# A fourth slot in the weight ring and the third gram buffer in dead columns, in a hybrid decoder block on eight cores

## Chip, cores and metric

One Trainium2 chip, eight cores, one program on all of them. The cores exchange nothing: each computes 128 of the 1024 tokens of the output. The time is the device time of the slowest core in microseconds (us), so a change counts only by what it does to the core that is last.

## What is computed

The block has three sub-blocks, each added to the residual stream:

```python
h = rms_norm(x, norm_mix_g); z = h @ w_in
o_gla  = gla_mixer(z[..., :N_GLA_COLS], ...)       # gated linear attention, 4 heads
o_rwkv = rwkv7_mixer(z[..., N_GLA_COLS:], ...)     # RWKV-7, 8 heads of 64
x = x + concat([o_gla, o_rwkv]) @ w_out
x = x + memory_cross_attention(rms_norm(x), rms_norm(mem), wq_mem, wkv_mem, wo_mem)
x = x + swiglu_ffn(rms_norm(x), w_gate_up, w_down)  # D_FF = 2816
return rms_norm(x, norm_final_g)
```

Sizes: 1024 tokens, width 1024, 256 memory tokens, everything float32. The RWKV recurrence needs the state of all earlier tokens, so every core runs the two mixers over the tokens up to its own (padded with zeros to 1024), in 8 chunks of 128, and only the last chunk is its own.

## The kernel before

Three stages follow each other on every core, and a block barrier stands between them.

**Projection** (`project_gla`): 27 weight tiles of w_in times the tokens; the GLA mixer runs between them. Grams of RWKV chunk 0 are already made here.

**RWKV block** (`rwkv`): a loop over the 8 chunks, `core(c, prev, after, nxt)`, written out by hand for each engine. In `core(c)` the engines merge the inverse of chunk c, finish chunk c-1, make the grams of chunk c+1 and prepare the keys of chunk c+2. The grams of a chunk are written by VectorE (L1741) to `gm[c % 3]`, three buffers in turn; the 16x16 diagonal blocks of a gram go through `solve_blocks`: 8 small DMAs to HBM, one back, a solve on GpSimd, one DMA out and 8 back (L1867 to L1874), all issued by SyncE (SP). Beside this the keys and values of the memory tokens are computed (`Memory`): 8 column blocks, each in two halves, from the first 8 units of the weight ring. Before that the two 128-row tiles of the memory tokens lie in lent places: `gm[2]` and `abk2`.

**Tail** (`tail`): out projection, cross-attention, FFN and last norm of the core's 128 tokens. It takes 45 units of weights, 8 to 52. A unit is 128x2048 float32, 1 MB. ScalarE rounds a unit to `w_hi` (L2185), VectorE makes the rest `w_lo` (L2268), and TensorE multiplies: 8 matmuls with `w_hi` (L2062, in the down projection L2146) and 4 with `w_lo` (L2065, L2151). `w_hi` and `w_lo` have SPLIT = 3 places each: unit n can be rounded when TensorE is done with unit n-3. Two units make a step: out0 is 8 and 9, out1 10 and 11, q0 12 and 13, q1 14 and 15.

All engines work in the order in which the program is written, and `rest_w(step)` and `round_w(step)` run ahead of their step:

```python
while split[0] <= min(last_unit[step] + SPLIT - 1, ring.n - 1):
```

So VectorE's `rest_w("out1")` makes the rest of units 8 to 13, and only behind it stands the addition `add("x1", ...)` (L2283), for which TensorE waits to turn the rows (L2075) for the norm and the q projection.

**The ring.** `Ring` has RING slots. `load(n)` waits until unit n-RING is freed; a unit is freed when VectorE has made its rest. In the RWKV block RING units are loaded first, right behind the memory tokens; two more after the solves of chunks 3, 5 and 7; the last two when VectorE is done with the last halves of the memory weights (units 6 and 7). In the tail three slots are added (MORE = 3): SP issues x, the gain row and then three units at once, and each further unit when a slot is free.

Of the kernel before, what the change touches and what calls it, by code (L numbers as in the profile page):

```python
# [25 lines left out]
P = 128  # L26
D = 1024
# [5 lines left out]
HALF = 512  # L33
NH = T // HALF
M = 256
# [8 lines left out]
RH, RN = 8, 64  # L44
RT = RH * RN // P
# [34 lines left out]


UNIT = 2048
RING = 3
FF_WIDTHS = [HALF] * (FF // HALF) + ([FF % HALF] if FF % HALF else [])
FF_GROUPS = len(FF_WIDTHS)

# [20 lines left out]
def tiles(nc, ctx, prefix, sems):  # L107

    def sb(name, shape, dtype=F32, side="left"):
        return ctx.enter_context(nc.sbuf_tensor(f"{prefix}_{name}", shape, dtype, side=side))  # L110

    def ps(name, shape):
        return ctx.enter_context(nc.psum_tensor(f"{prefix}_{name}", shape, F32))

    def sem(name):
        return sems.enter_context(nc.semaphore(f"{prefix}_{name}"))
    return sb, ps, sem
# [708 lines left out]
class Memory:  # L826
# [16 lines left out]
    def open(self, ctx, tok, squares, h, bank):  # L843

        sb, _, _ = tiles(self.nc, ctx, "mem_early", None)
        self.tok, self.squares, self.bank = tok, squares, bank
        self.h, self.h_hi, self.h_lo = h, sb("h_hi", [P, KD, M], F32R), sb("h_lo", [P, KD, M], F32R)
        self.w_hi, self.w_lo = sb("w_hi", [P, KD // 2, M], F32R), sb("w_lo", [P, KD // 2, M], F32R)
        self.total, self.root, self.rstd = (sb(n, [P, MC]) for n in ("total", "root", "rstd"))
        self.turned = bank[:, 4:6, :].rearrange("p b (f t) -> p (b f) t", t=P)  # L850
# [130 lines left out]
class RwkvTiles:  # L981
# [50 lines left out]
    def open(self, nc, ctx):  # L1032

        sb, _, _ = tiles(nc, ctx, "rwkv", None)
        self.abk2 = sb("abk2", [P, 3 * RH * RN])
        for n, name in enumerate("abk"):
            self.tok[name].append(self.abk2[:, n * RH * RN:(n + 1) * RH * RN])
        self.tok["v"] = [sb(f"tok_v{u}", [P, RH * RN])[:, :] for u in range(HELD)]
        self.gm += [sb(f"gm{u}", [P, RH, RN + P])[:, :, :] for u in (1, 2)]
        self.set_grams()  # L1040
        self.px = [sb(f"px{u}", [P, RH, RN]) for u in range(2)]
        self.nx.append(sb("nx1", [P, RH, RN])[:, :, :])
        self.qp = sb("qp", [P, 2, HALF])
        self.hu = sb("hu", [P, RH, RN])
        self.wt = sb("wt", [P, RT, P])
        self.state, self.entry = sb("state", [P, RT, RN]), sb("entry", [P, RT, RN])

    def flat(self, b):
# [592 lines left out]
def rwkv_gpsimd(nc, pool, k, t):  # L1641
    for c in range(1, NC):
        solve(nc, pool, t, c)
        merges(nc, pool, k, t, c)
# [217 lines left out]
def solve_blocks(sp, t, c, raw_blocks, solved_blocks):  # L1862

    flat = t.small[:, :, :].rearrange("p s t -> p (s t)")
    sp.wait_ge(t.gram_dve, at(GRAM_DVE, "gram3", c))
    for inverse, small in diagonal_blocks(t, c, raw_blocks):
        sp.dma_start(small, inverse).then_inc(t.spread, 16)  # L1867
    sp.wait_ge(t.spread, SPREAD * c + 16 * P // BLOCK)
    sp.dma_start(flat, raw_blocks[c]).then_inc(t.spread, 16)
    sp.wait_ge(t.gram_pool, at(GRAM_POOL, "solved", c))  # L1870
    sp.dma_start(solved_blocks[c], flat).then_inc(t.gathered, 16)
    sp.wait_ge(t.gathered, SPREAD * c + 16)
    for inverse, small in diagonal_blocks(t, c, solved_blocks):
        sp.dma_start(inverse, small).then_inc(t.gathered, 16)  # L1874


def rwkv(nc, k, t, z, memory, ring, raw_blocks, solved_blocks):

    with ExitStack() as ctx:
        t.open(nc, ctx)  # L1880
        lent = t.gm[2].rearrange("p h t -> p (h t)")[:, 0:D]
        memory.open(ctx, (lent, t.abk2[:, 0:D]), z["kv"][:, :, 0:M // 2], z["kv"][:, :, 0:M], t.bank)
        with nc.Block() as block:
            @block.sync
            def _(sp):
                memory.load(sp)
                ring.load(sp, 0, RING)
                units = RING
                for c in range(1, NC):
                    solve_blocks(sp, t, c, raw_blocks, solved_blocks)  # L1890
                    if c >= 3 and c % 2:
                        ring.load(sp, units, units + 2)
                        units += 2
                ring.load(sp, units, MEM_PIECES // 2 + RING)

            @block.tensor
            def _(pe):
                rwkv_tensor(nc, pe, k, t, memory)

            @block.scalar  # L1900
            def _(act):
                rwkv_scalar(nc, act, k, t, memory)

            @block.gpsimd
            def _(pool):
                rwkv_gpsimd(nc, pool, k, t)

            @block.vector
            def _(dve):
                rwkv_vector(nc, dve, k, t, memory)  # L1910


class Ring:
# [3 lines left out]
    def __init__(self, nc, ctx, sems, units):  # L1917
        self.units = units
        self.n = units.shape[0]
        self.sems, self.nc = sems, nc  # L1920
        self.slots = [ctx.enter_context(nc.sbuf_tensor(f"ring{r}", [P, UNIT], F32, side="right")) for r in range(RING)]
        self.landed = [sems.enter_context(nc.semaphore(f"ring_landed{r}")) for r in range(RING)]
        self.freed = {}
        self.wide_from = self.n

    def widen(self, ctx, first, slots):

        for r in range(RING, RING + slots):
            self.slots.append(ctx.enter_context(self.nc.sbuf_tensor(f"ring{r}", [P, UNIT], F32)))
# [429 lines left out]
def block_kernel(nc, x, mem, w_in, gla_wa2, rwkv_w2, rwkv_a2, rwkv_g2, units, consts, params, rows, out):  # L2359
# [10 lines left out]
    with keep:  # L2370
# [41 lines left out]
        with ExitStack() as mixers:  # L2412
            rz = hold(mixers, "z_rwkv", [P, 2 * RT + 1, T])
            z = dict(r=r, g_lo=g_lo, k=rz[:, 0:RT, :], v=rz[:, RT:2 * RT, :], lo=rz[:, 2 * RT:, :], kv=rz[:, 0:2 * RT, :])
            low = LowRank(nc, mixers, sems, rwkv_w2, rwkv_a2, rwkv_g2, k.row["rwkv_w0"])
            shared = Shared(hold(mixers, "shared", [P, sum(SHARED.values())]))
            banks = mixers.enter_context(nc.psum_tensor("banks", [P, 8, HALF], F32))
            t = RwkvTiles(nc, mixers, sems, z, low, shared, banks)
            with ExitStack() as gla_only:
                gz = shared("z_gla").rearrange("p (f t) -> p f t", t=T)  # L2420
                z.update(gla_k=gz[:, 0:GF, :], gla_v=gz[:, GF:GF + GH, :], gla_lo=gz[:, GF + GH:, :])
                z.update({n: shared(n).rearrange("p (f t) -> p f t", t=P) for n in ("gla_q", "gla_g")})
                rstd = hold(gla_only, "rstd", [P, T])
                project_gla(nc, k, sems, x, w_in, z, rstd, rz, gla_wa2, low, og[:, :, :],
                            shared, banks, t, *small_blocks)
            ring = Ring(nc, keep, sems, units)
            memory = Memory(nc, k, keep, sems, mem, ring)
            rwkv(nc, k, t, z, memory, ring, *small_blocks)
# [52 lines left out]
```

## Time and profile before

| | |
|---|---|
| median of 3 runs | 788.61 us (786.31 to 796.02) |
| the profiled execution | 789.12 us |
| its slowest core (2), first to last instruction | 787.4 us |
| spans of its eight cores | 763.6 to 787.4 us |
| TensorE busy on core 2 | 701.9 us (89%) |
| VectorE, ScalarE, GpSimd busy | 406.6, 352.1, 201.1 us |
| moved by DMA on core 2 | 81.00 MB |

The profiled execution's time is 1.7 us longer than the span of its slowest core, and 0.5 us above the median. All cores run the same program on the same amount of data, yet their spans differ by 24 us, at mean granted TensorE clocks of 0.908 to 0.934 of full speed. The RWKV block of core 2 begins at about 301 us and its tail at 608 us.

### The profile page before, as it was taken

The page shows a single profiled execution, that of the slowest core. Times are in us where ns is not written, and L with a number is a line of the kernel's source. Part 1 is how long each engine was busy: PE and PEld are TensorE (multiplying, and loading weights), DVE is VectorE, ACT ScalarE, POOL GpSimd, SP SyncE. Part 2 cuts the span into 40 slices and gives each one's busy share as a digit, 9 for nine tenths or more (in the row PEclk, how much of TensorE's full clock was granted, in tenths as well). Part 3 has the DMA queues.
Part 4 walks back from the last instruction along what each step waited for, and adds up shares of the span by engine and source line. Part 5 has one row for each costly group of instructions (what it writes and reads, how often), then busy time and mean ns, then how long its engine had stood idle before and what let it go on. Part 6 is the DMA issues. An engine that isn't in the chain of part 4 may idle for free. (4 is left out here: it accounts for less than half of the span.)

```text
span 787.4 us, 14177 instructions; the slowest of 8 cores (763.6 to 787.4 us)
## 1 busy us (share of the span) xinstructions
PE 701.9 (89%) x6016; PEld 590.3 (75%) x6016; DVE 406.6 (52%) x506; ACT 352.1 (45%) x500; POOL 201.1 (26%) x330
## 2 busy tenths in 40 slices
PE   2699999999999986989989898979995788899995
PEld 2588898877778774869778787878983566688884
DVE  1322220123376374665675676763215762689894
ACT  3715131123345344654645555523213562687773
POOL 2832322312114381605071633615000000000000
PEclk9697979999999997567999999999778898999998
DMA  6412111200102105000003003000312990689990
GB/s 198 177 68 84 54 55 53 76 32 27 54 27 74 41 7 218 9 8 12 5 11 117 8 9 117 9 8 12 111 55 56 337 381 27 214 268 333 357 378 27
DMA packets 34081, 81.00 MB, mean 103 GB/s; under 512 B 20433, under 2 KB 21474, under 8 KB 27234
## 3 DMA queue, kind: packets, MB, share of 16 engines
q1 hardware_dynamic: 34018, 80.09, 30.1%
q8 instruction: 48, 0.79, 0.4%
q14 instruction: 15, 0.12, 0.1%
HBM read 78.50 MB, written 1.57 MB: 102 GB/s over the span
## 5 line engine op out<-in xcount | busy, mean ns | idle before, releaser
L418 PE MATMUL banks<-proj_h_hi,proj_w_hi 128*128 128x512 f32 (+2 forms) x344 | 130.9, 380 | 2.8 <-DVE shared L704 2.8
L418 PE MATMUL banks<-proj_h_hi,proj_w_lo 128*128 128x512 f32 (+2 forms) x344 | 128.0, 372 | 0.0
L418 PE MATMUL banks<-proj_h_lo,proj_w_hi 128*128 128x512 f32 (+2 forms) x344 | 127.9, 372 | 0.0
L559 POOL TENSOR_TENSOR proj_w_lo<-proj_w,proj_w_hi 128x512 fp32r<-128x512 f32 x54 | 70.5, 1327 | 172.8 <-ACT proj_w_hi L442 172.6
L2268 DVE TENSOR_TENSOR tail_w_lo<-ring,tail_w_hi 128x2048 fp32r<-128x2048 f32 x45 | 102.4, 2289 | 23.2 <-ACT tail_w_hi L2185 23.1
L2185 ACT CAST tail_w_hi<-ring 128x2048 fp32r<-128x2048 f32 x45 | 85.6, 1911 | 28.2 <-PE tail_bank L2065 13.0
L442 ACT CAST proj_w_hi<-proj_w 128x512 fp32r<-128x512 f32 x54 | 30.8, 618 | 125.5 <-PE banks L418 125.5
L418 PEld LDWEIGHTS banks<-proj_h_hi,proj_w_hi 128*128 128x128 f32 x344 | 68.5, 199 | 15.2 <-DVE shared L704 3.2
L418 PEld LDWEIGHTS banks<-proj_h_hi,proj_w_lo 128*128 128x128 f32 x344 | 68.3, 199 | 10.8
L418 PEld LDWEIGHTS banks<-proj_h_lo,proj_w_hi 128*128 128x128 f32 x344 | 68.4, 199 | 10.2 <-issue 0.2
L1619 POOL TENSOR_TENSOR shared<-shared 64x14 f32<-64x14 f32 (+6 forms) x112 | 37.2, 332 | 149.3 <-DMA shared<-raw_blocks 141.2
L2062 PE MATMUL tail_bank<-tail_w_hi,tail_a_hi 128*128 128x512 f32 (+1 forms) x128 | 49.3, 390 | 9.7 <-ACT tail_w_hi L2185 7.5
L2062 PE MATMUL tail_bank<-tail_w_hi,tail_a_lo 128*128 128x512 f32 (+1 forms) x128 | 48.5, 384 | 0.0
L1622 POOL TENSOR_TENSOR shared<-shared 64x14 f32<-64x14 f32 (+6 forms) x112 | 40.4, 361 | 8.8
L725 DVE TENSOR_TENSOR shared<-banks,rstd 128x1024 f32<-128x1024 f32 x7 | 8.6, 1225 | 57.3 <-PE banks L418 57.3
L2062 PEld LDWEIGHTS tail_bank<-tail_w_hi,tail_a_hi 128*128 128x128 f32 x128 | 24.6, 192 | 17.0 <-issue 8.3
L1192 PE MATMUL banks<-consts,shared 128*128 128x128 f32 x96 | 17.9, 340 | 18.3 <-DVE shared L1730 15.9
L1637 POOL TENSOR_TENSOR shared<-shared,consts 128x256 f32<-128x256 f32 x32 | 33.3, 1069 | 0.0
L2065 PE MATMUL tail_bank<-tail_w_lo,tail_a_hi 128*128 128x512 f32 (+1 forms) x128 | 32.5, 379 | 0.0
L1192 PEld LDWEIGHTS banks<-consts,shared 128*128 128x128 f32 x96 | 13.1, 170 | 22.5 <-DVE shared L1730 18.1
L401 PE MATMUL banks<-consts,z_rwkv 128*128 128x128 f32 x64 | 12.5, 365 | 18.2 <-DMA z_rwkv<-in_x 15.3
L2062 PEld LDWEIGHTS tail_bank<-tail_w_hi,tail_a_lo 128*128 128x128 f32 x128 | 24.7, 193 | 4.4
(348 smaller groups left out, 1489.8 us busy)
## 6 DMA issues: line engine op xcount, KB each, us to landing
ring<-in_units SPq DMA_DIRECT2D x53, 1024.0 KB, 10.0
proj_w<-in_w_in SPq DMA_DIRECT2D x27, 512.0 KB, 3.3
z_rwkv<-in_x SPq DMA_DIRECT2D x8, 512.0 KB, 11.5
raw_blocks<-rwkv_gm SPq DMA_DIRECT2D x40, 8.0 KB, 1.6
rwkv_gm<-solved_blocks SPq DMA_DIRECT2D x40, 8.0 KB, 1.8
consts<-in_consts SPq DMA_DIRECT2D x1, 576.0 KB, 3.8
shared<-raw_blocks SPq DMA_DIRECT2D x8, 64.0 KB, 2.1
solved_blocks<-shared SPq DMA_DIRECT2D x8, 64.0 KB, 1.9
```

The lines of the kernel that those rows point to most:

```text
L401: mm = nc.tensor.transpose(turn_b[:, c % 2, f, :], tok[:, c, f * P:(f + 1) * P], k.const["ident"])
L418: mm = nc.tensor.matmul(bank[:, u, h, 0:width], a[:, u, kt, :], b[:, kt, cols], start=(kt == 0 and m == 0), stop=(kt == KD - 1 and m == 2))
L442: nc.scalar.copy(w_hi[:, n % 2, ks], w[:, n % RAW, ks]).then_inc(w_rounded, 1)
L559: nc.gpsimd.tensor_tensor(w_lo[:, n % 2, ks], w[:, n % RAW, ks], w_hi[:, n % 2, ks].bitcast(F32), ALU.subtract).then_inc(w_split, 1)
L1192: ins = nc.tensor.transpose(bank[:, n, f * P:(f + 1) * P], x[:, f, :], k.const["ident"])
L1619: tt(product, y[:, above, j:j + 1].to_broadcast(shape), y[:, j:j + 1, after].to_broadcast(shape), ALU.mult).then_inc(t.solving, 1)
L1622: tt(y[:, above, after], y[:, above, after], product, ALU.add).then_inc(t.solving, 1)
L1637: nc.gpsimd.tensor_tensor(t.merge[:, lv, HS[g], :], t.nmat[:, HS[g], :], masks(k.const[f"merge{width}"], 4), ALU.mult).then_inc(t.gram_poo ...
L2062: mm(bank[:, b, 0:width], a[i * per + kt], whi[:, kt, :], start=(i + kt == 0 and a is hi), stop=False)
L2065: ins = mm(bank[:, b, 0:width], hi[i * per + kt], wlo[:, kt, :], start=False, stop=(i == units - 1 and kt == per - 1))
L2185: copy(w_hi[:, (n - first_unit) % SPLIT, :], raw[:, 0, :]).then_inc(w_rounded, 1)
L2268: tt(w_lo[:, u, :], ring.unit(dve, n, UNIT)[:, 0, :], w_hi[:, u, :].bitcast(F32), ALU.subtract).then_inc(w_split, 1)
```

## The change

RING goes from 3 to 4. The room comes from the third gram buffer: `gm[2]` has no storage of its own any more but is columns 0 to 191 of the 8 feature tiles of keys and values, which hold chunks 0 and 1 and are read by then. The first memory tile was lent that buffer; it now gets `hu_wt`, one tensor in which `hu` and `wt` lie side by side.

```diff
-RING = 3
+RING = 4
...
-        self.gm += [sb(f"gm{u}", [P, RH, RN + P])[:, :, :] for u in (1, 2)]
+        self.gm += [sb("gm1", [P, RH, RN + P])[:, :, :], self.z["kv"][:, :, 0:RN + P]]
...
-        self.hu = sb("hu", [P, RH, RN])
-        self.wt = sb("wt", [P, RT, P])
+        self.hu_wt = sb("hu_wt", [P, 2 * HALF])
+        self.hu = self.hu_wt[:, 0:HALF].rearrange("p (h t) -> p h t", h=RH)
+        self.wt = self.hu_wt[:, HALF:].rearrange("p (f t) -> p f t", f=RT)
...
-        lent = t.gm[2].rearrange("p h t -> p (h t)")[:, 0:D]
-        memory.open(ctx, (lent, t.abk2[:, 0:D]), z["kv"][:, :, 0:M // 2], z["kv"][:, :, 0:M], t.bank)
+        memory.open(ctx, (t.hu_wt[:, :], t.abk2[:, 0:D]), z["kv"][:, :, 0:M // 2], z["kv"][:, :, 0:M], t.bank)
```

## Rows read from the trace of the kernel before

**Rows 1.** All cores: span and mean granted clock.

```profile
core 1: 786.9 us, clock 0.917
core 2: 787.4 us, clock 0.908
...
core 5: 785.5 us, clock 0.918
```

**Rows 2.** Core 2, chain that ended last: start us, length us, what.

```profile
609.99 14.11 DMA ring<-in_units
...
624.11 1.91 ACT tail_w_hi L2185
...
628.25 1.29 DVE tail_res L2283 x2
...
633.72 2.11 PE tail_bank L2062 x8
...
636.73 1.81 PE tail_bank L2062 x8
...
639.45 1.81 PE tail_bank L2062 x8
...
649.25 5.39 PE tail_bank L2102 x16
```

**Rows 3.** Core 2, ScalarE in order of time, with its waits.

```profile
618.72 1.91 ACT L2185 CAST tail_w_hi<-ring 128x2048 fp32r<-128x2048 f32 x1 [3.97 <-DMA ring<-in_units]
621.42 1.92 ACT L2185 CAST tail_w_hi<-ring 128x2048 fp32r<-128x2048 f32 x1 [0.79 <-DMA ring<-in_units]
```

**Rows 4.** Core 2, TensorE in order of time: the end of unit 10.

```profile
620.63 1.07 PE L2065 MATMUL tail_bank<-tail_w_lo,tail_a_hi 128*128 128x512 f32 x4
```

**Rows 5.** Core 4, chain that ended last, the same place of the tail.

```profile
609.47 1.93 ACT tail_w_hi L2185
...
613.62 1.29 DVE tail_res L2283 x2
...
618.38 2.11 PE tail_bank L2062 x8
```

**Rows 6.** Core 2, window: us, TensorE busy (x), granted clock, DMA share, GB/s.

```profile
629.60:631.60 2.00, 2.00 (x9) 0.50 0.99 348
```

**Rows 7.** Core 4, window at the same operations, same columns.

```profile
614.90:616.00 1.10, 1.04 (x9) 1.00 1.10 365
```

**Rows 8.** Core 1, ScalarE in order of time, with its wait.

```profile
622.18 1.91 ACT L2185 CAST tail_w_hi<-ring 128x2048 fp32r<-128x2048 f32 x1 [1.56 <-DMA ring<-in_units]
```

**Rows 9.** Core 1, chain that ended last.

```profile
629.28 1.29 DVE tail_res L2283 x2
...
650.48 3.71 PE tail_bank L2102 x16
```

**Rows 10.** Core 2, the SP queue: issue time, length, DMA, count.

```profile
302.14 2.16 SPq L1949 DMA_DIRECT2D ring<-in_units  x3
...
333.40 3.62 SPq L1874 DMA_DIRECT2D rwkv_gm<-solved_blocks  x8
...
575.44 19.65 SPq L1949 DMA_DIRECT2D ring<-in_units  x2
```

**Rows 11.** Core 2, TensorE in order of time: chunk 1's merge begins.

```profile
358.05 1.92 PE L1360 MATMUL banks<-rwkv_gm,shared 64*64 64x32 f32 x32
```

**Rows 12.** Core 2, the DMAs of L1874, from issue to landing.

```profile
DMA to landing us min/median/max: 1.6/1.8/4.1
```

**Rows 13.** Core 2, two lines: durations in ns, first and last start.

```profile
L885 DVE TENSOR_TENSOR z_rwkv<-banks,params x2: 1204/1214/1224, 330.2 to 336.2; 128x1024 f32<-128x1024 f32 x2
L725 DVE TENSOR_TENSOR shared<-banks,rstd x7: 1224/1225/1226, 50.6 to 149.1; 128x1024 f32<-128x1024 f32 x7
```

**Rows 14.** Core 5, chain that ended last.

```profile
607.28 15.69 DMA ring<-in_units
...
714.83 12.48 DMA ring<-in_units
```

## Prediction

> **What bounds the kernel now.** First the list of all cores: the time is that of the last core, and three of them end within 2 us, cores 2, 1 and 5 [rows 1]. So the change must be followed on all three. Then the chain of work that ended last on core 2. From 609.99 us it is followed back to the landing of a unit: three units are issued at once when the tail begins, and the third, unit 13, takes 14.11 us to land. ScalarE rounds it at 624.11 us, VectorE makes its rest, and only at 628.25 us comes the addition of the out projection [rows 2]. Nothing in that addition needs unit 13. It stands behind it, because VectorE works in program order and `rest_w("out1")` reaches two units past its step. After that point the chain of core 2 has no DMA in it up to its end: it is TensorE, with the short hand-overs of the norms and the attention. So the ring holds core 2 back at one place. ScalarE's timeline shows how late it is there: it waited for the landings of the first and the second of the three units too, and rounded them at 618.72 and 621.42 us [rows 3].
>
> **Reference for the same place without the wait.** On core 4 the unit was there when its place in `w_hi` came free. It was rounded at 609.47 us, the addition followed at 613.62 us, 4.15 us later, and the q projection at 618.38 us, 4.76 us after the addition [rows 5]. On core 2 the first of these steps takes 4.14 us, the second 5.47 us [rows 2].
>
> **The change, part by part.**
>
> Ring in the RWKV block. Before, unit n waits for unit n-3 to be freed, now for n-4; but at each of the hand-placed loads the first unit is one higher too. So after chunk 3's solve the loads wait for units 0 and 1 in both kernels, then 2 and 3, then 4 and 5, and the last pair for 6 and 7. Every issue keeps its moment and carries the next unit. The last pair, issued from 575.44 to 595.1 us [rows 10], was units 9 and 10 and becomes 10 and 11. Nothing is newly waited for, and no wait goes away. Only at the block's start is there one DMA more.
>
> That extra 1 MB lies on the SP queue between the first three units and the small DMAs of chunk 1's solve. It costs some 0.7 us of issue (2.16 us for three), and it can delay the small DMAs, which share the DMA engines with it, by the transfer of one unit: 2.7 us by the spacing of the two landings in [rows 3]. The cover is large. The 8 DMAs that bring chunk 1's solved blocks back are issued from 333.40 to 337.0 us [rows 10] and land at most 4.1 us later [rows 12], at 341.1 us; TensorE begins that chunk's merge at 358.05 us [rows 11]. 17 us are left, so I cost it at nothing. With the cover gone it would be about 3 us.
>
> Third gram buffer in the columns of keys and values. It is written in chunks 2 and 5 only, and read by the merges. VectorE, in the same order as before, has finished with the memory tiles there before it writes the gram of chunk 2, so no wait is added. What changes is the step between heads, from 768 B to 4 KB. The nearest rows: a 128x1024 product written to pieces 4 KB apart took 1.214 us, one written without gaps 1.225 us [rows 13]. I take nothing. `hu` and `wt` change place alone, and the first memory tile in them is read out before either is written. Nothing, too.
>
> Tail. It begins with units 8 to 11 landed or landing since 595 us, and the three issued at once are 12, 13 and 14 in place of 11, 12 and 13. The total at that moment is the same (x, the gain row, three units), so I give them the same landings: on core 2 12 is there at 618.7, 13 at 621.4 us. Unit 11 is no longer late, and 13, the one that matters, is the second and not the third. What is next late is its place in `w_hi`: TensorE must be through with unit 10, whose last matmuls run from 620.63 to 621.70 us [rows 4]. So it is rounded at 621.8 us, not at 624.11, and the addition comes 4.15 us later, at 625.9 in place of 628.25 us: **2.3 us**.
>
> Then the clock. On core 2 TensorE idled until the addition, and the eight transposes after it ran at a granted clock of 0.50, which is 1.2 GHz [rows 6]; on core 4, with a short pause, the same ones ran at 1.00, 2.4 GHz [rows 7]. That is most of why core 2 needs 5.47 us from the addition to the q projection and core 4 4.76. With the pause cut by 2.3 us I expect core 4's pace: **0.7 us**. Not certain, so the range runs from 0 to 0.7 here.
>
> From there on everything moves forward as a block. In the attention the score matmuls took 5.39 us on core 2 [rows 2] and 3.71 us on core 1 [rows 9], the same work at different clocks. Which one a core gets after a shift of 3 us I can't say: up to 1.7 us either way, zero in the sum.
>
> **Sum per core.** Core 2: 2.3 + 0.7 = 3.0, 787.4 becomes 784.4. Core 1: its second landing was at 622.18 us [rows 8], later than its `w_hi` place, so its addition comes at 622.18 + 4.15 = 626.3 in place of 629.28 us [rows 9]; 2.95 and 0.7 make 3.6, 786.9 becomes 783.3. Core 5 begins with the same late landing, 15.69 us [rows 14]; with the same 3 us it ends near 782.5. So core 2 stays last. 789.12 - 3.0 = 786.1 us for the profiled execution, which stood 0.5 us above the median: **785.6 us**.
>
> **Rivals.**
>
> A. The stream of weights sets the FFN on the core that is last. There a slot gains again, since one unit less is left to fetch. For it: on core 5 the chain runs through a landing in the FFN, 12.48 us [rows 14]; with 4.2 us for rounding and rest that is a loop of 16.7 us for 6 slots, 2.78 us a unit, against 2.72 us that TensorE takes for one (639.45 - 636.73 in [rows 2]). Against: 33 units at 0.06 us make 2 us at most, `w_hi` and the ring take up part of it, and the chains of cores 1 and 2 have no such landing. It would give 3.0 + 2.0 = 5.0, 783.6 us. The Trainium skill, in HBM Reference, section Specifications, gives each core of a pair about 358 GB/s when both stream, which would be 2.93 us for such a unit, slower than TensorE's pace throughout the FFN (an estimate from that page); by it the stream would have to run dry in 33 units on every core, and core 2's chain doesn't show that.
>
> B. The gain is there but can't be seen. The slowest core of an execution is chosen by the clock that the cores were granted in the first 600 us; the spans of the eight cores differ by more than the gain. If the last core in a run is one like core 4, whose unit was in time, nothing is gained: 788.6 us. For it: the runs before differ by 10 us. Against: all three cores that are last here had the late landing.
>
> C. The other side: the gram buffer with a 4 KB step costs. Place: in chunks 2 and 5 VectorE's 4 gram writes, 4 transposes and 4 additions, and TensorE's reads, on a path where VectorE and TensorE hand over to each other all the time. It decides against the change when it costs more than 3.0 us over two chunks, 0.13 us on each of the 24 VectorE instructions. At twice that, 6 us lost and 3 gained, the time is 791.6 us. Against it stands [rows 13], no cost on a write with that step.
>
> D. The extra unit at the start of the block delays chunk 1. It decides only once the delay passes 17 us, which would take 5 more units. No time of its own.
>
> **How the numbers follow.** Forecast 0.60, rival A 0.13, B 0.17, C 0.08, the rest (an unforeseen clock or placement effect, either sign) 0.02. Forecast's own range: gains from 2.3 (no clock gain) less 1.7 to 3.7 plus 1.7, 783.2 to 788.0. The range for all takes in A's 783.6 less the 1.7 of the attention clock, 781.9, and B's 788.6 with the 1.7 above it, 790.3. I set 781.5 to 790.5. Differences under 2% (15.8 us) are about what this kernel's runs can't tell from no change; every case lies within it: faster 0.02, same 0.96, slower 0.02.
>
> **What would show the steps.** In the trace after, on cores 1 and 2: ScalarE rounds unit 11 as soon as its place is free, with no wait for a DMA; the chain no longer begins at a ring landing, or at one about 11.5 us long (the second); the time from the tail's start to its first addition falls by 2 to 3 us; the transposes behind it run at 1.00. On SP the four units at the block's start, and the same later moments. Durations at L1741, L1815 and L1829 in chunks 2 and 5 equal to the others. I would be wrong if the three landings of the tail get later (then the second comes when the third did), if the merges of chunks 2 and 5 grow, or if the order of the cores changes so that one without the late landing is last.

## The result and the profile after

| | before | after |
|---|---|---|
| median (15 runs each) | 788.61 us | 783.70 us |
| ratio, 95% interval | | 0.9954 [0.9932, 0.9976] |
| profiled execution's slowest core | 787.4 us (core 2) | 780.2 us (core 4) |

The change makes the kernel faster by 3.6 us in 788.6 (1.9 to 5.4), measured against 3.0 forecast; the medians' difference of 4.9 us holds chance in it. Runs of either kernel in which the cores of a die were granted a lower clock are left out of the ratio.

All cores of the changed kernel, span and mean granted clock, as in [rows 1]:

```profile
core 1: 775.3 us, clock 0.922
...
core 3: 777.4 us, clock 0.920
core 4: 780.2 us, clock 0.918
core 5: 761.0 us, clock 0.948
```

Which core is last has changed, and the spans are still 19 us apart (24 before). So core 4 after is not compared with core 4 before, but with the cores that were last then. Its chain at the tail's beginning (start us, length us, what), to be read against [rows 2] and [rows 5]:

```profile
605.15 12.49 DMA ring<-in_units
...
617.66 1.92 ACT tail_w_hi L2185
...
621.82 1.29 DVE tail_res L2283 x2
...
626.56 2.11 PE tail_bank L2062 x8
```

The chain still comes from a landing, but from that of the second of the three units: 12.49 us, where it was 14.11 for the third. From the rounding to the addition it takes 4.16 us and from the addition to the q projection 4.74 us, both at core 4's pace of before. The tail of this core began at 603.8 us, so its addition comes 18.0 us after it; on core 2 before it was 20.1 us.

ScalarE of the same core, and then of core 3, both in order of time with what they waited for, against [rows 3]:

```profile
612.15 1.91 ACT L2185 CAST tail_w_hi<-ring 128x2048 fp32r<-128x2048 f32 x1 [1.76 <-PE tail_bank L2065]
614.90 1.91 ACT L2185 CAST tail_w_hi<-ring 128x2048 fp32r<-128x2048 f32 x1 [0.83 <-PE tail_bank L2065]
617.66 1.91 ACT L2185 CAST tail_w_hi<-ring 128x2048 fp32r<-128x2048 f32 x1 [0.85 <-DMA ring<-in_units]
```

```profile
612.98 1.92 ACT L2185 CAST tail_w_hi<-ring 128x2048 fp32r<-128x2048 f32 x1 [0.85 <-DMA ring<-in_units]
616.29 1.91 ACT L2185 CAST tail_w_hi<-ring 128x2048 fp32r<-128x2048 f32 x1 [1.40 <-DMA ring<-in_units]
```

Units 11 and 12 now wait for their place in `w_hi` on core 4. On core 3 it is the landings that come last: unit 13 is rounded 14.2 us after the tail's start there, on core 4 13.8 us. So the two limits, landing and place, have come within a microsecond of each other, as the prediction's sum had them on cores 1 and 2.

The clock, in windows of core 4 (us, TensorE busy, granted clock, DMA share, GB/s): the transposes behind the addition, against [rows 6], and the score matmuls.

```profile
623.00:625.00 2.00, 1.85 (x10) 1.00 1.02 352
642.00:647.60 5.60, 5.50 (x17) 0.70 0.59 244
```

The transposes run at a granted clock of 1.00, 2.4 GHz, as forecast. The window of the scores has a mean of 0.70: a part of them runs at 1.2 GHz.

Since the last core is chosen by what happened to it before the tail, the tail itself is the better measure. The table takes four moments of every core: the tail's start (first start at L2188), the first and the last addition at L2283, and the final addition (L2349). Means over the eight cores, us, with the lowest and the highest:

| | start to first addition | to last L2283 | on to L2349 (FFN) | whole tail |
|---|---|---|---|---|
| before | 19.7 (17.8 to 21.9) | 51.2 | 99.0 (98.4 to 100.3) | 174.1 to 181.2 |
| after | 18.0 (17.7 to 18.4) | 51.3 | 98.4 (98.4 to 98.6) | 175.3 to 176.4 |

The addition is done in two halves, one instruction each, and the first column takes the first half; TensorE turns the rows only when both are done. Before and after, the second half follows the first by 0.6 us on every core, so the column can be compared between the two.

The three cores that were last before (1, 2 and 5) had 21.9, 20.1 and 21.6 us in the first column. Their tails took 179.5, 179.1 and 180.0 us; after the change every tail lies between 175.3 and 176.4. The change takes away the spread of the cores more than it moves their best: four cores before had 17.8 to 18.7 us already, and such cores gain little or nothing there.

The rest of the forecast's bookkeeping. Rows of the gram write on core 4 (durations ns, min/median/max), the third with the 4 KB step:

```profile
L1742 DVE TENSOR_TENSOR shared<-banks,consts x12: 541/553/558, 248.6 to 487.6; 128x384 f32<-128x384 f32 x12
L1742 DVE TENSOR_TENSOR rwkv_gm<-banks,consts x12: 544/556/558, 301.7 to 528.3; 128x384 f32<-128x384 f32 x12
L1742 DVE TENSOR_TENSOR z_rwkv<-banks,consts x8: 545/554/558, 340.6 to 453.3; 128x384 f32<-128x384 f32 x8
```

SP at the block's start on core 4, against [rows 10], and the merge of chunk 1, against [rows 11]:

```profile
297.78 2.99 SPq L1949 DMA_DIRECT2D ring<-in_units  x4
305.41 7.91 SPq L1868 DMA_DIRECT2D raw_blocks<-rwkv_gm  x8
319.15 0.46 SPq L1870 DMA_DIRECT2D shared<-raw_blocks  x1
...
335.85 3.62 SPq L1875 DMA_DIRECT2D rwkv_gm<-solved_blocks  x8
```

```profile
352.61 1.92 PE L1361 MATMUL banks<-rwkv_gm,shared 64*64 64x32 f32 x32
```

The small DMAs do stand behind the fourth unit. From the first of the eight to the one that reads them back it is 13.7 us here; over the eight cores 11.6 us on the mean, against 8.7 before, so the unit costs 3.0 us (2.7 forecast). The last issue of solved blocks ends at 339.5 us and leaves 13.1 us to the merge; over all cores 9.7 to 19.7 us, where it was 13.3 to 21.0. On core 5, with the 9.7, the landing takes up to 3.3 us of it. The cover holds, but it is thinner than core 2's row alone had let me think.

### The profile page after: what moved, and what is told of

The parts are those of the page before. It is cut to its first block and busy times, and to the rows that moved or that the text cites. A ratio compares the mean times of both kernels' runs of the same rounds, so it can differ in the third digit from the quotient of the medians.

```text
span 780.2 us, 14177 instructions; the slowest of 8 cores (761.0 to 780.2 us)
## 1 busy us (share of the span) xinstructions
PE 695.8 (89%) x6016; PEld 583.5 (75%) x6016; DVE 406.7 (52%) x506; ACT 352.3 (45%) x500; POOL 199.1 (26%) x330
## 5 line engine op out<-in xcount | busy, mean ns | idle before, releaser
L2268 DVE TENSOR_TENSOR tail_w_lo<-ring,tail_w_hi 128x2048 fp32r<-128x2048 f32 x45 | 102.3, 2289 | 21.2 <-ACT tail_w_hi L2185 21.1
L2062 PE MATMUL tail_bank<-tail_w_hi,tail_a_hi 128*128 128x512 f32 (+1 forms) x128 | 49.3, 390 | 10.4 <-ACT tail_w_hi L2185 7.5
L1638 POOL TENSOR_TENSOR shared<-shared,consts 128x256 f32<-128x256 f32 x32 | 31.5, 1016 | 0.7 <-PE banks L1361 0.7
L741 DVE TENSOR_TENSOR proj_raw<-banks,rstd 128x1024 f32<-128x1024 f32 x9 | 11.0, 1225 | 32.5 <-PE banks L418 32.5
```

The lines of the kernel that those rows point to most:

```text
L1638: nc.gpsimd.tensor_tensor(t.merge[:, lv, HS[g], :], t.nmat[:, HS[g], :], masks(k.const[f"merge{width}"], 4), ALU.mult).then_inc(t.gram_poo ...
L2062: mm(bank[:, b, 0:width], a[i * per + kt], whi[:, kt, :], start=(i + kt == 0 and a is hi), stop=False)
L2268: tt(w_lo[:, u, :], ring.unit(dve, n, UNIT)[:, 0, :], w_hi[:, u, :].bitcast(F32), ALU.subtract).then_inc(w_split, 1)
```

## The experiments

**One: the buffers without the slot.** Edit, on the changed kernel:

```diff
-RING = 4
+RING = 3
```

> The changed kernel with RING back at 3: only the third gram buffer and hu_wt are moved, the ring is that of the kernel before. Theory (the gain is all in the tail's first landing): no difference from before, ratio 1.000 within 0.002; L1742 (the gram write) at 0.55 us in chunks 2 and 5 as in the others. Rival C (the 4 KB step costs): slower by 3 us or more, ratio 1.004 or above.

Measured: 0.9997 [0.9981, 1.0013]. No difference. With the row of L1742 above this settles rival C: the interval leaves a loss of 1.0 us at most, where the rival needed more than 3, and the move of the gram buffer and of `hu` and `wt` costs nothing that can be measured.

**Two and three: depth and head start apart.** The slot does two things. One more unit is there when the tail begins, and the tail's ring is seven deep and not six. Two, on the kernel before:

```diff
-MORE = 3
+MORE = 4
```

> The kernel before with MORE = 4: seven slots in the tail, as after the change, but only three in the RWKV block, so no unit more is there when the tail begins; four are then issued at once. Theory: unit 13 is still the third of those issued at the tail's start, so the first addition comes as late as before: ratio 1.000 (within 0.002). Rival A (the depth of the ring in the FFN is what counts): a gain of 2 to 3.6 us, ratio 0.9955 to 0.9975.

Three, on the changed kernel:

```diff
-MORE = 3
+MORE = 2
```

> The changed kernel with MORE = 2: four slots in the RWKV block, six in the tail as before the change. Theory: the whole gain stays, 3 to 3.6 us, ratio 0.995 to 0.9965, and the first addition comes some 18 us after the tail's start on all cores. Rival A: no gain, ratio 1.000.

Measured: depth alone 1.0013 [0.9995, 1.0030], head start alone 0.9940 [0.9921, 0.9958]. The gain is the head start's. The first addition comes 17.7 to 21.4 us after the tail's start with depth alone, 17.7 to 18.1 us with the head start alone. ScalarE of the last core (5) with depth alone shows that four units issued at once don't bring the third sooner:

```profile
620.38 1.92 ACT L2185 CAST tail_w_hi<-ring 128x2048 fp32r<-128x2048 f32 x1 [3.91 <-DMA ring<-in_units]
623.62 1.92 ACT L2185 CAST tail_w_hi<-ring 128x2048 fp32r<-128x2048 f32 x1 [1.33 <-DMA ring<-in_units]
626.88 1.90 ACT L2185 CAST tail_w_hi<-ring 128x2048 fp32r<-128x2048 f32 x1 [1.34 <-DMA ring<-in_units]
```

With the head start alone the chain of the last core (4) has no landing there any more, only TensorE's end of unit 10, the rounding and the addition:

```profile
618.62 0.92 PE tail_bank L2065 x4
...
619.62 1.93 ACT tail_w_hi L2185
...
623.78 1.29 DVE tail_res L2283 x2
```

Depth has an effect too, in the FFN: there it is 98.4 us on all eight cores with seven slots and no head start, and 98.4 to 100.3 us with the head start and six slots, like before. In these profiles the cores with the longest FFN were not the last ones. That can happen, though: with the six slots of experiment one the last core (3) took 102.1 us for its FFN, 3.7 more than the others' best. What decides is the measured time, and with six slots (three) it came out no worse than with seven.

**Four: the order instead of the slot.** If the addition waits for unit 13 only because it stands behind it on VectorE, the same time must be had with no slot at all. On the kernel before:

```diff
-                def rest_w(step):
+                def rest_w(step, ahead=SPLIT - 1):
...
-                    while split[0] <= min(last_unit[step] + SPLIT - 1, ring.n - 1):
+                    while split[0] <= min(last_unit[step] + ahead, ring.n - 1):
...
-                rest_w("out1")
+                rest_w("out1", 1)
```

> The kernel before, RING = 3, with one edit: VectorE adds the out projection right behind the rest of unit 12 and makes that of unit 13 later, with those of the q projection. No slot more, no byte earlier. Theory (the addition waits only because it stands behind unit 13 in VectorE's order): the addition comes at the landing of unit 12 plus 4.15 us or at the end of unit 11 on TensorE, whichever is later: 2.7 us earlier than before on the late cores, about 18 us after the tail's start, ratio 0.995 to 0.997, as much as the change. Rival (the late landing holds something else too, ScalarE or TensorE): under 1 us, ratio above 0.999.

Measured: 0.9953 [0.9933, 0.9973], as much as the change. VectorE of the last core (4) in order of time:

```profile
623.88 2.29 DVE L2268 TENSOR_TENSOR tail_w_lo<-ring,tail_w_hi 128x2048 fp32r<-128x2048 f32 x1 [0.61 <-ACT tail_w_hi L2185]
626.09 1.28 DVE L2283 TENSOR_TENSOR tail_res<-tail_res,tail_bank 128x512 f32<-128x512 f32 x2
...
630.78 4.47 DVE L2268 TENSOR_TENSOR tail_w_lo<-ring,tail_w_hi 128x2048 fp32r<-128x2048 f32 x2
```

The rest at 623.88 us is that of unit 12; the addition follows it, and units 13 and 14 come behind the norm. The first addition is 17.2 us after the tail's start on this core, 15.1 to 18.6 us over the eight. Unit 13 is as late as ever, rounded 16.5 us after the tail's start, and the addition doesn't wait for it any more. So it was VectorE's order that tied the addition to unit 13; what bounds it on this core now is unit 12's landing. TensorE starts the q projection 21.9 us after the tail's start on the mean over the cores, where it was 24.8 before and is 22.8 after the change.

**Five and six: the order at three places, with the old and the new ring.** On top of four's edit, on either kernel:

```diff
-                rest_w("q1")
+                rest_w("q1", 1)
...
-                rest_w("wo1")
+                rest_w("wo1", 1)
```

> The kernel before, RING = 3, with the same reordering on VectorE at three places: the rest of the unit two past the step is made behind the addition of the out projection, behind the scaling of q, and behind the addition of the memory attention. Theory: the first is worth what e4 was (3.7 us); at the other two the chain of before shows 1.5 us and 1.8 us of the same kind, the time from the end of TensorE's last unit to VectorE's next step, so 6 to 7 us together, ratio 0.991 to 0.993. Rival (the rests that were put off are then missing where TensorE wants them): no more than e4, 0.995.

> The changed kernel with the reordering at the three places. Theory: slot and order remove the same wait at the first place, so they do not add up there; after the change 1.4 us are left at it (the place in w_hi), with 1.5 and 1.8 at the others: 3.6 + 4.7 = 8.3 us under before, ratio 0.988 to 0.991. If slot and order were independent gains it would be 0.984.

Their first runs gave no ratio, only profiles. Both were run again:

> e5 again, the three places reordered with the old ring. From the trace of e5: its tail is 172 to 175 us long against 174 to 181 before, with an FFN of 101 us against 98.4, since the ring now runs dry there. Theory: ratio 0.991 to 0.994. Rival (the puts-off cost as much as they give): 0.9955 or above.

> e6 again, the changed kernel with the three places reordered. From the trace of e6: the tail is 170.6 to 171.1 us long on every core, 5.5 us under the changed kernel and 8.5 us under the late cores of before. Theory: ratio 0.988 to 0.990.

Measured: old ring with the order 0.9904 [0.9871, 0.9937], new ring with the order **0.9859** [0.9796, 0.9922], the lowest of all ratios, from three runs only. The two intervals overlap, so these times don't separate the two rings. The second interval holds both what was expected (0.988 to 0.990) and 0.984, the value for independent gains. Against the measured 0.9954 of the change it is 7.5 us more, though with an interval of 5 us to either side. The tails are sharper: 172.1 to 175.0 us and 170.6 to 171.1 us in the first profiles, against 175.3 to 176.4 after the change, so 5 to 5.5 us more than the change gives. The mean tail is 178.2 us before, 176.0 after the change, 173.3 with the order on the old ring and 170.7 on the new one (in the second profiles 172.2 and 170.8). By piece (means): first addition 16.6 and 15.2 us, to the last L2283 47.1 and 48.1, FFN 101.3 and 99.1. In the chain of core 2 of the second kernel TensorE goes from its last weights over the idle matmuls (L2081, whose result nobody reads) right into the transposes, and the rounding and the rest are gone from it:

```profile
621.15 0.91 PE tail_bank L2065 x4
622.05 1.72 PE tail_bank L2081 x4
623.77 0.45 PE tail_bank L2075 x4
```

At the first place I had expected 1.4 us over the change. The first column falls by 2.8, but that is the first half of the addition, which now runs under TensorE's last unit. VectorE of the same core shows the halves apart:

```profile
621.11 0.68 DVE L2283 TENSOR_TENSOR tail_res<-tail_res,tail_bank 128x512 f32<-128x512 f32 x1
622.09 0.69 DVE L2283 TENSOR_TENSOR tail_res<-tail_res,tail_bank 128x512 f32<-128x512 f32 x1 [0.30 <-PE tail_bank L2065]
```

The transposes start 17.9 us after the tail's start on the mean, against 19.4 after the change, and the q projection 21.2 against 22.8: 1.5 us, as expected. Both halves are added at 622.78 us on this core, and the transposes start at 623.77, when the idle matmuls are through; the last 1.0 us is theirs.

From the start of the q projection to the last addition the second kernel takes 42.1 us, the changed kernel 46.6: 4.5 us less, where the two other places had been put at 3.3. Part of it is the clock. The score matmuls take 3.71 us on all eight cores, and after the change 5.15 to 5.39 on six of them, which is 1.2 us on the mean. The FFN is 0.7 us longer than after the change.

With the old ring something else shows. The chain of the last core (7) runs through three landings in the FFN:

```profile
707.11 13.55 DMA ring<-in_units
720.69 1.92 ACT tail_w_hi L2185
722.63 2.30 DVE tail_w_lo L2268
724.95 13.99 DMA ring<-in_units
738.96 1.92 ACT tail_w_hi L2185
...
743.23 13.13 DMA ring<-in_units
...
756.38 1.92 ACT tail_w_hi L2185
```

From the rounding at 720.69 us to that at 756.38 us it is twice around the six slots, 35.7 us for 12 units, 2.97 us each, against TensorE's 2.72. So rival A's mechanism, which added nothing measurable in the change itself, shows here: with the weights wanted sooner, the slot is worth more in the FFN. 101.3 - 99.1 = 2.2 us of the second kernel's advantage are in the FFN (1.4 us in the second profiles, 100.5 and 99.1).

**Seven: less in front of the late unit.** On the kernel before, the gain row's DMA issued behind the ring's last unit:

```diff
-                sp.dma_start(gain_row[:, :], k.row["norm_final_g"]...)
                 ring.load(sp, first_unit + RING, ring.n)
+                sp.dma_start(gain_row[:, :], k.row["norm_final_g"]...)
```

> The kernel before with the DMA of the gain row (512 KB written) issued behind the last unit of the ring and not ahead of units 11 to 13. Theory: the three landings of the tail's start come earlier by the transfer of that row, 1.3 us at the pace of 2.7 us for 1 MB, and with them the addition: ratio 0.998 (0.9965 to 0.9995). Rival (the landings are late for another reason than what is queued ahead of them): 1.000.

> e7 again, the old ring with the gain row behind it. Theory as there: 1.3 us, ratio 0.998 (0.9965 to 0.9995), and the first addition 17.7 to 20 us after the tail's start. Rival: 1.000.

The first gave no ratio, the second 1.0042 [0.9975, 1.0110], which decides nothing. By the profiles the first addition comes 18.6 us after the tail's start on the mean in both (17.7 to 20.0), against 19.7 before and 20.0 and 19.8 in experiments one and two, which have the same order: 1.1 to 1.4 us sooner, near the 1.3 forecast. That the time follows was not shown. Together with the new ring and the order:

> The changed kernel with both, the reordering at three places and the gain row behind the ring. Theory: after slot and order the landings at the tail's start hold nothing any more, so the gain row adds nothing that can be told from e6: within 0.002 of it, 0.988 to 0.991.

No ratio here either. On its profile the first addition comes after 15.0 to 15.3 us, against 15.0 to 15.4 in six: nothing left for the row to give.

**The change again**, beside five, six and seven in their second runs:

> The changed kernel again, beside the other three on one chip. Theory: 0.9954 as at first (0.993 to 0.998); the first addition of the tail 17.7 to 18.4 us after its start and the FFN 98.4 us on every core.

Measured: 0.9992 [0.9860, 1.0125], too wide to say anything. In its profile the start to first addition was 17.8 to 18.7 us on all eight, near the first profile's 17.7 to 18.4. The FFN took the expected 98.4 us on cores 0 to 3 only; on the others, with a granted clock of 0.81 from 670 to 770 us, it took 112.8.

## Why the prediction was right, and where it was off

The likeliest case was the right one. Point by point:

- **One place, one wait.** Right, and shown from two sides: one unit more at the tail's start takes it away (three), and so does another order on VectorE with the old ring (four). Depth without head start doesn't (two). Why the landings are later on the cores whose tail begins late is not shown; seven suggests that what is issued ahead of them is a part of it.
- **2.3 us on core 2, 2.95 us on core 1.** Core 2's is right, core 1's was too small. From the tail's start to the addition core 2 had 20.1 us and has 17.9, core 1 21.9 and 18.2, core 5 21.6 and 17.9: 2.1, 3.6 and 3.7 us less. I had kept core 1's second landing where it was, 14.7 us after the tail's start; in the execution after the change every second landing came by 14.2 us.
- **The second landing "about 11.5 us long".** It was 12.49 us on core 4 and still the start of the chain there.
- **0.7 us from the clock.** It came where it was forecast, and was lost again further on. The step from the addition to the q projection is 4.75 us on all cores, where cores 1, 2, 5 and 6 had 5.46. But from the first to the last addition of L2283 the mean is 51.3 us against 51.2 before. On cores 1, 5 and 6 the transposes had run at 1.2 GHz and the scores at 2.4 (3.71 us, as in [rows 9]); after the change the scores take 5.15 to 5.39 us on six of eight cores, before on four. Core 2, whose scores ran at the low clock in both, and core 6, whose ran at the high one in both, kept it (52.4 us became 51.7, 51.4 became 50.2); cores 1 and 5 did not (51.0 became 51.3, 51.2 became 51.7). The prediction had the scores as an open 1.7 us either way at zero in the sum, and should have priced the clock over the whole stretch. That the shorter pause is what lowered the clock of the scores is not shown. Both stretches can run at 2.4 GHz: core 3 before had 4.75 us to the q projection and 3.71 us for the scores, and so had core 4 of experiment five, here in one window with the columns of [rows 6]:

```profile
608.00:670.00 62.00, 53.57 (x242) 1.00 0.73 263
```

- **The sum.** 3.0 us forecast, 3.6 us measured, with an interval that holds both. The tails of the three cores that were last took 179.5 us on the mean, and all tails after the change 176.0: 3.5 us. Of these 3.1 are in the first column, where the forecast had 2.3 to 2.95. Of the clock's 0.7, 0.2 is left at the last addition, and the rest of the 3.5 is in the FFN. So the sum is near for the right main reason, with a first term that was too small on two cores and a clock term that did not last.
- **Rival A, the stream.** Its mechanism is real and I had it too small: I took 2.78 us a unit from one loop of core 5. The next landings in the same chain of core 5 before the change are

```profile
731.61 13.60 DMA ring<-in_units
...
749.49 12.85 DMA ring<-in_units
```

  and from one to the other it is 17.88 us for six units, 2.98 us each. On core 4 after the change the DMA engines are busy without a pause between 700 and 745 us, at 345 GB/s:

```profile
700.00:745.00 45.00, 45.00 (x207) 37.25 (x206) 39.95 (x22) 32.98 (x21) 0.00 (x0) 1.00 1.00 345
```

  (the columns are us, the busy time of TensorE, its weight loads, VectorE, ScalarE and GpSimd, the clock, the DMA share, GB/s). At that pace a unit of 1.05 MB takes 3.04 us, and TensorE uses one up in 2.72. The Trainium skill, in HBM Reference, section Specifications, gives a core about 358 GB/s when both of its pair stream. The 345 GB/s here, and the 353 that the 2.97 us of five come to, lie 4 and 1% under it. The prediction held against that rate that the FFN of core 2 doesn't run dry. That didn't follow, as a full ring is a reserve: during the attention the DMA share of core 2 before is 0.01 (660 to 670 us), so every slot was filled. By estimate from 3.04 and 2.72 us, 33 units use up some 10 us of it, and six slots at 2.72 us hold 16. What the slot adds in depth is that reserve: ScalarE waited 10.4 us for landings from 680 us on in core 5 before, 4.4 us in the worst core after, and on no core with depth alone.

```profile
ACT tail_w_hi L2185 <- DMA ring<-in_units: 10.4, 13, 1.4
```

```profile
ACT tail_w_hi L2185 <- DMA ring<-in_units: 4.4, 5, 1.6
```

- **Rival B, not to be seen.** The interval of the first measurement excludes it; that of the later one (`after_b`) could not have.
- **Rival C, the 4 KB step.** Shown to be nothing, by one and by the rows of L1742.
- **Rival D, chunk 1.** Right that it is covered, with 9.7 us from the last issue to the merge on the closest core, where the prediction had 21 on core 2.
- **"Core 2 stays last."** Wrong, and of no weight: which core is last is drawn anew in each execution. What counted was that all three cores that were last had the late landing.

## What to carry to other kernels

When a consumer waits for a prefetched buffer, look at what it stands behind before adding a buffer: here one step moved in VectorE's order was worth as much as a slot of 1 MB (0.9953 and 0.9954). Three steps moved, together with the slot, gave 0.9859; what the slot adds to the three is seen in the tails only, 1.5 to 2.6 us. Measure a stage from its own start on every core, not only the slowest core's total, up to the instruction that the next engine waits for. Price the clock over the whole stage, not only at the place where it changes. A ring's depth pays only where the stream falls behind its consumer, and that place moves when something else gets faster.

## What the runs showed of the hardware

Three 1 MB units issued within 2 us at the tail's start landed in order. On the four cores with late landings (before) they were rounded 10.5 to 11.3, 13.2 to 14.9 and 15.9 to 17.7 us after the tail's start; with a fourth issued behind them (two) it was 9.7 to 11.7, 12.9 to 14.2 and 15.8 to 17.2 us on five such cores. With a fourth 1 MB transfer in front of eight 8 KB ones it took 3.0 us longer on the mean until these were read back (11.6 against 8.7). After the change the low clock was gone from the transposes on the four cores that had it, and the score matmuls took over 5 us on six cores where it had been four, at no net gain from the first to the last addition of L2283 (51.3 against 51.2 us).
